# Sixteen modulation steps inside prompt attention: one per unit, or four at a time

### What does this kernel compute?

```python
mod = jax.nn.silu(c) @ lp['w_ada'] + lp['b_ada']
sh_m, sc_m, g_m, sh_f, sc_f, g_f = jnp.split(mod[:, None, :], 6, axis=-1)
h = x * (1.0 + sc_m) + sh_m
...
o_a = (gb[..., 0:1] * o_cmp + gb[..., 1:2] * o_slc + gb[..., 2:3] * o_win).reshape(B, T, NSA_Q)
...
o_c = jnp.einsum('gbth,gbthd->bthd', wd, jnp.stack(outs, axis=0)).reshape(B, T, DIL_HPG * HD)
...
x = layer_norm(DEEPNORM_ALPHA * x + g_m * mix, lp['ln1_g'], lp['ln1_b'])
hf = x * (1.0 + sc_f) + sh_f
...
x = layer_norm(DEEPNORM_ALPHA * x + g_f * f, lp['ln2_g'], lp['ln2_b'])
```

### What does the change do?

The sixteen steps are made in four groups, all four steps of a group in a row, in passes 2, 10, 21 and 34. The first four pieces of `w_ada` are loaded ahead of the stage's other loads (`qC`, `kC`, `vC`); ScalarE scales `qC` in pass 16 instead of 8. The two turnings of the modulation follow from the list, in passes 13 and 37 instead of 14 and 27; the output turnings, which share the bank with the modulation, come in passes 41, 43, 45, 47, 49 and 53.

```diff
-    mod_at = [4 + l for l in range(KD)] + [17 + l for l in range(KD)]
+    mod_at = [2] * 4 + [10] * 4 + [21] * 4 + [34] * 4
     turn_at = [mod_at[KD - 1] + 3, mod_at[2 * KD - 1] + 3]
 
-    outs = [(31, 0, 4), (33, 4, 4), (35, 8, 4), (38, 12, 4), (46, 16, 4), (53, 20, 4)]
+    outs = [(41, 0, 4), (43, 4, 4), (45, 8, 4), (47, 12, 4), (49, 16, 4), (53, 20, 4)]
@@ block.sync
+                def step(l):
+                    t = (2 + 2 * (l // KD)) * KD * P
+                    sp.dma_start(wada[:, l % 4, :], a["w_ada"][0, l % KD * P:(l % KD + 1) * P, t:t + ADA_W]).then_inc(wl[l % 4], 16)
+
+                for l in range(4):
+                    step(l)
                 for buf, name in ((qC, "qc"), (kC, "kc")):
...
-                for l in range(2 * KD):
-                    if l >= 4:
-                        sp.wait_ge(mstep, l - 3)
-                    t = (2 + 2 * (l // KD)) * KD * P
-                    sp.dma_start(wada[:, l % 4, :], a["w_ada"][0, l % KD * P:(l % KD + 1) * P, t:t + ADA_W]).then_inc(wl[l % 4], 16)
+                for l in range(4, 2 * KD):
+                    sp.wait_ge(mstep, l - 3)
+                    step(l)
                 new_cache_rows(sp, a, m["token_rows_out"])
@@ block.tensor
-                    if i in mod_at:
-                        l = mod_at.index(i)
+                    for l in [l for l in range(2 * KD) if mod_at[l] == i]:
                         if l == KD:
                             pe.wait_ge(mread, 1)
@@ block.scalar
-                    if i == 8:
+                    if i == 16:
                         act.wait_ge(loadedC, NLOADC)
```

### What did one profiled run look like?

How to read it: one execution, slowest core, us unless ns; L and a number is a source line. 1 busy time by engine, 2 the same in 40 slices (tenths; PEclk the granted TensorE clock), 3 DMA queues, 4 the chain that set the end, 5 groups by cost and what they waited for, 6 DMA issues and landing times. The chain is left out here.

```text
span 2285.6 us, 39762 instructions
## 1 busy us (share of the span) xinstructions
PE 1902.4 (83%) x16606; PEld 1694.1 (74%) x16606; DVE 1221.6 (53%) x2033; ACT 571.8 (25%) x1239; POOL 196.9 (9%) x231
## 2 busy tenths in 40 slices
PE   3987888979898699979789998647599399999995
PEld 1887777868788698968646776435598299999993
DVE  3125657666553256857647764582374844544435
ACT  1235323232122123313235543223431000000000
POOL 0000000000011142312000000243000000000000
PEclk7999999989999889989859966778799699999996
DMA  6547653425357587666475100756471223222211
GB/s 240 146 130 218 180 153 119 139 89 164 122 185 235 163 273 200 195 157 158 93 281 161 24 1 7 245 201 213 132 215 34 55 84 93 84 85 84 87 42 39
DMA packets 335696, 315.59 MB, mean 138 GB/s; under 512 B 119389, under 2 KB 294037, under 8 KB 330014
## 3 DMA queue, kind: packets, MB, share of 16 engines
q1 hardware_dynamic: 312318, 195.17, 29.5%
q0 software_dynamic: 21952, 115.65, 15.2%
q10 hardware_dynamic: 1248, 2.23, 0.3%
HBM read 285.51 MB, written 79.71 MB: 160 GB/s over the span
## 5 line engine op out<-in xcount | busy, mean ns | idle before, releaser
L308 PE MATMUL inp_acc<-hh,inp_wh 128*128 128x272 f32 (+1 forms) x1072 | 343.4, 320 | 44.2 <-DVE inp_wl L280 24.0
L308 PE MATMUL inp_acc<-hh,inp_wl 128*128 128x272 f32 (+1 forms) x1072 | 317.3, 296 | 0.0
L308 PE MATMUL inp_acc<-hl,inp_wh 128*128 128x272 f32 (+1 forms) x1072 | 317.0, 296 | 0.0
L308 PEld LDWEIGHTS inp_acc<-hh,inp_wh 128*128 128x128 f32 (+1 forms) x1072 | 208.5, 194 | 66.8 <-issue 33.9
L280 DVE TENSOR_TENSOR inp_wl<-inp_w,inp_wh 128x1024 fp32r<-128x1024 f32 (+1 forms) x67 | 81.2, 1212 | 260.0 <-ACT inp_wh L460 259.5
L308 PEld LDWEIGHTS inp_acc<-hl,inp_wh 128*128 128x128 f32 (+1 forms) x1072 | 209.3, 195 | 3.5 <-issue 3.2
L308 PEld LDWEIGHTS inp_acc<-hh,inp_wl 128*128 128x128 f32 (+1 forms) x1072 | 208.5, 194 | 0.5
L289 PE MATMUL ffn_acc<-ffn_hh,ffn_wh 128*128 128x272 f32 x704 | 146.9, 290 | 36.3 <-DVE ffn_wl L280 36.3
L1364 PE MATMUL cmp_pH<-cmp_RTh,cmp_w1h 128*128 128x256 f32 (+1 forms) x512 | 153.1, 299 | 0.0
L1364 PE MATMUL cmp_pH<-cmp_RTl,cmp_w1h 128*128 128x256 f32 (+1 forms) x512 | 149.6, 292 | 0.0
L1364 PE MATMUL cmp_pH<-cmp_RTh,cmp_w1l 128*128 128x256 f32 (+1 forms) x512 | 149.0, 291 | 0.0
(11 more groups left out here) (494 smaller groups left out, 4075.2 us busy)
## 6 DMA issues: line engine op xcount, KB each, us to landing
inp_w<-in_w_in_dram SPq DMA_DIRECT2D x66, 512.0 KB, 7.3
out_dram<-in_cache_dil_dram POOLq DMA_DIRECT2D x64, 511.0 KB, 5.3
ffn_w<-in_w_ffn_dram SPq DMA_DIRECT2D x60, 512.0 KB, 3.8
shared<-in_cache_dil_dram SPq DMA_DIRECT2D x192, 86.0 KB
pat_wada<-in_w_ada_dram SPq DMA_DIRECT2D x16, 1024.0 KB, 5.1
PT<-inp_o SPq DMA_DIRECT2D x58, 272.0 KB, 4.6
ada_wada<-in_w_ada_dram SPq DMA_DIRECT2D x8, 1024.0 KB, 9.0
out_dram<-in_cache_dil_dram POOLq DMA_DIRECT2D x16, 508.0 KB, 8.6
```

The lines of the kernel that those rows point to most:

```text
L308: i = pe.matmul(out, l, r, start=(first and n == 0), stop=(last and n == 2))
```

### How long did it take before?

| what | value |
|---|---|
| time, median of 3 runs | 2283.52 us (2254.11 to 2319.35) |
| the profiled execution: its time, its span | 2287.39 us, 2285.6 us |
| granted TensorE clock, mean over the span | 0.887 |
| PE busy over the span | 1902.4 us (83%) |
| DVE busy | 1221.6 us (53%) |
| ACT busy | 571.8 us (25%) |
| loads of `w_ada` in this stage | 16 of 1024 KB, 5.1 us median to landing |

### Faster or slower?

New time over old: 1.0162, so slower.

| what | before | after |
|---|---|---|
| median, range, runs | 2289.29 us, 2254.11 to 2319.35, 10 | 2307.4 us, 2295.12 to 2313.47, 10 |
| ratio, 95% interval | | 1.0162, 1.0114 to 1.021 |
| the profiled execution: its time, its span | 2287.39 us, 2285.6 us | 2294.14 us, 2292.3 us |
| granted TensorE clock, mean | 0.887 | 0.882 |

The change makes the kernel slower, by 1.6% in this ratio and by 18.1 us or 0.8% between the medians. The ratios in this document leave out executions more than 1.5% above the fastest of the same kernel beside them, so they are not the quotients of the medians, and ratios of kernels that were measured apart do not compare.

A forecast was written before the change was run, and what follows sets the result against it. Prompt attention was taken as bound by TensorE or its round trip with VectorE, and by TensorE's clock. Terms of -7, +13 and -11 us summed to -5 us, leaned further to 2275 us, between 2248 and 2304 us.

The forecast's parts named there:

- the strongest way to slower: Units 11 to 20, without steps, leave TensorE gaps; its clock falls, 45 us of work stretch by 25; no separate chance.
- Four steps in the first gap: Four units in, first weight pieces load earlier and four steps fill the 8.4 us standstill: about -7 us.
- The other twelve steps: Steps in the later groups: four in a row hide nothing, 1.6 us each, against 0.5 us singly: +13 us.
- The late clock: About 1331 to 1406 us: unit 34's group and later output turnings keep the clock up; up to 28 us, 4 in 10.

### Why was the prediction wrong?

**The main cause of the measured outcome.** The time went from 2289.29 to 2307.4 us because the change also moved a 2.75 us scaling on ScalarE from pass 8 to pass 16, where no modulation step gives TensorE work. TensorE waited 1.80 us for ScalarE, its granted clock went from 1.00 to 0.50 right behind that (the first fall), and it stayed at half until the group of steps in pass 21, about 37 us later. Units 16 to 21 took 43.7 us instead of 26.2. With the scaling back in pass 8 and all else as changed, they took 24.3 us and the kernel 2256.19 us: 51.2 us less, and 38 us under the kernel before beside it. About 20 us of these are the first fall by itself: in a pair of kernels whose late passes were filled with matmuls for nothing, so that the clock hardly fell there, the place of the scaling alone was worth 20.3 us (2278.4 against 2258.06). The other 31 us or so go, for the most part, with a second fall of the clock, in the last third of the stage, which is longer with the scaling in pass 16 (that stretch took 114.0 us in the profiled execution and 92.4 us with the scaling in pass 8); why it is longer is not shown.

**The step that failed: the moved scaling was put at nothing.** The diff moves it, but the sum has no term for it, though it is one instruction of 2.75 us on an engine that TensorE waits for in every pass. The prediction did name a fall of the clock between units 11 and 20 as the strongest way to slower, at about 2315 us, but as a rival outside its sum, and it gave the reason as passes without steps. That reason is refuted: with the scaling in pass 8 those passes have no steps either, and the clock held at 1.00. The place of the fall was right; that 2315 us came so near is in part luck, as it holds 13 us for the groups of steps that were not paid. ScalarE's own time was cheap, about 2 us: with matmuls of 1.92 us for nothing in TensorE's wait the scaling stayed in pass 16, the clock held, and the kernel took 2267.41 us.

**Four steps in the first gap, -7 us: right until pass 8, then given back.** Unit 8 started 39.3 us into the stage instead of 45.1. But from there to unit 16 it took 35.1 us instead of 29.1. The clock, at half since the stage before, came back with the steps in both kernels: about 45 us into the stage with one step per pass, and about 52 us into it with the group in pass 10.

**The other twelve steps, +13 us: wrong.** A step was priced at 3.2 us at half clock by a unit at the very start, which does not multiply with values yet. A full unit without a step takes 4.06 us at half clock, so a step costs 6.07 - 4.06 = 2.0 us there, and a group of four at full clock took 3.64 us, 0.91 us a step instead of 1.6. Nor had one step per pass been hidden: at full clock units 16 to 21 took 24.3 us with a group of four and 26.2 us with five single steps, which makes about 1.1 us for a single step. At full clock grouping saved a little instead of costing 1.1 us a step.

**The late clock, -11 us in the mean: not there in the profiled pair.** The group in pass 34 did not hold the clock. The second fall came 24.2 us after unit 32 began, against 20.9 us before, a difference of about the group's own 3.64 us, and it lasted about 68 us instead of about 78. Units 32 to end took 114.0 us instead of 115.2. In another execution of the changed kernel the fall lasted only 17 us and this stretch took 92.4 us, and so it did with the scaling in pass 8. The price named for it, up to 28 us, was of the right size (115.2 - 92.4 = 22.8 us), and by the times of its executions the changed kernel hardly ever earned it with the scaling in pass 16.

**The sum.** In the profiled pair the stage grew by 12.3 us: +0.2 up to unit 16, +17.5 to unit 21, -4.2 to unit 32, -1.2 to the end. The range of 2248 to 2304 us missed the 2307.4 us because the moved scaling had no place in it; without the move the kernel took 2256.19 us.

The Trainium skill, in "TensorE: Matmul & The Clock Gate", section "HAM oscillation — how this bites in real kernels", says that waits between bursts of matmuls drop TensorE to its lower clock and that the price is paid again at each such wait. These traces agree in part: the wait of 1.80 us was followed by the fall to 0.50, and filling it with 1.92 us of matmuls kept 1.00. But this wait is shorter than those of the page's example, and behind two waits of 0.2 and 0.35 us the clock fell in one execution of the changed kernel and held in another.

**What stays open.** In the changed kernel the second fall lasted 68 us where the clock fell behind those two short waits, and 17 us where it held there and fell about 10 us later, behind a wait of 1.30 us. What decides between the two, and why the scaling in pass 16 nearly always ends in the long one, was not settled. The profiled execution of the changed kernel took 2294.14 us, 13 us under the median, and no trace shows what made the others longer. The scaling alone, moved to pass 16 in the kernel before, gave 2316.89 us, 22 us above it, of which its one trace shows only 3.4 us between units 16 and 21.

### What carries over to other kernels?

Price every moved instruction of a diff by who waits for it in its new place, also those that look like housekeeping. Here a wait of under 2 us on TensorE set off a loss of ten times that and more, because the clock fell and the units that followed did not bring it back. A long instruction of another engine belongs where TensorE has work that does not wait for it: matmuls for nothing in the wait kept the clock here; the scaling beside a group of steps was not run. Grouping the steps takes that cover away from the passes in between. When time is lost with every engine as busy as before, read the clock and the instruction count by window before the waits.

### What did the runs show of the hardware?

- TensorE can be recorded as busy for 10.00 of 10 us over 20 us while its clock stays at 0.50 (1226 to 1246 us, 30 and 32 matmul records against 64 and 70 at full clock). In the changed kernel the clock rose to 1.00 while the group of 128x512 matmuls that began at 1249.54 us ran.
- More work made the kernel faster: 16 matmul records for nothing in one wait took it from 2303.45 to 2267.41 us. Ten more steps for nothing late in the stage, with the outputs turned later, gave 2278.4 us, where the changed kernel had taken 2307.4 us at another time.
- The same two waits of TensorE, 0.2 and 0.35 us, were followed by a fall of its clock to 0.50 in one execution of the changed kernel and not in another; the stretch behind them took 114.0 and 92.4 us.
